# Attention rounds of the last hybrid layer and the second block, issued in pairs

## The edit

In the second hybrid layer (L = 1) and in the second block's attention the loop takes two rounds at a time: transposes of both, scores of the two that follow, values of both, then the projections that had been spread over the two rounds. ScalarE's and VectorE's lists are put in the same order; the scaling of round 1 moves ahead of the copies of round 0. In the second block VectorE does one half of a modulation before the scaling of the next two rounds and one after it, and the row maxima of the first mLSTM head come after the copies of rounds 6 and 7. The first hybrid layer keeps its order. The diff, cut to the paired parts:

```diff
@@ TensorE, hybrid layer
-                for p in range(len(rounds)):
-                    nsa_transposes(p)
-                    if p + 2 < len(rounds):
-                        nsa_scores(p + 2)
-                    if p:
-                        nsa_values(p - 1)
-                    if p in gate_after[L]:
-                        gate_columns_t(gate_after[L].index(p) + 1)
...
+                def paired_rounds():
+
+                    for p in range(0, len(rounds), 2):
+                        nsa_transposes(p)
+                        nsa_transposes(p + 1)
+                        if p == 6:
+                            mixed_transposes(1)
+                            first_rows(1)
+                            first_rows(2)
+                        else:
+                            nsa_scores(p + 2)
+                            nsa_scores(p + 3)
+                        nsa_values(p)
+                        nsa_values(p + 1)
+                        if p == 0:
+                            gate_columns_t(1)
+                            gate_columns_t(2)
+                        elif p == 2:
+                            gate_columns_t(3)
                             pe.wait_ge(sem("ctx_columns"), 2)
+                            for n in range(4):
                                 context(n)
+                        elif p == 4:
+                            for n in range(4, 8):
+                                context(n)
+                            mixed_transposes(0)
+                            first_rows(0)
@@ TensorE, second block's attention
-            for p in range(len(rounds)):
+            for p in range(0, len(rounds), 2):
                 if p:
                     attn_transposes(p)
-                if p + 2 < len(rounds):
-                    attn_scores(p + 2)
-                if p:
-                    attn_values(p - 1)
-                if 1 <= p < 7:
-                    branch_gate(2 * p - 2)
-                    branch_gate(2 * p - 1)
+                attn_transposes(p + 1)
                 if p == 6:
...
-                if p == 7:
+                else:
+                    attn_scores(p + 2)
+                    attn_scores(p + 3)
+                attn_values(p)
+                if p == 6:
                     mlstm_scores(0)
-            branch_gate(12)
-            attn_values(len(rounds) - 1)
+                    branch_gate(12)
+                attn_values(p + 1)
+                if p < 6:
+                    for n in range(4):
+                        branch_gate(2 * p + n)
@@ VectorE, hybrid layer
+                def paired_rounds():
+
+                    nsa_scale(1)
+                    for p in range(0, len(rounds), 2):
+                        prob_columns(p)
+                        prob_columns(p + 1)
+                        if p < 6:
+                            nsa_max(p + 2)
+                            nsa_max(p + 3)
+                        if p == 0:
+                            centre(0)
...
+                        if p < 6:
+                            nsa_scale(p + 2)
+                            nsa_scale(p + 3)
@@ VectorE, second block's attention
             attn_max(1)
-            for p in range(len(rounds)):
+            attn_scale(1)
+
+            def attn_columns(p):
                 bank = full(dve, ("aT_", 2 * p + 1))
                 free(dve.tensor_copy(softT[:, p % 2, 512:1024], bank[:, :]), ("aT_", 2 * p + 1))
-                if p + 1 < len(rounds):
-                    attn_scale(p + 1)
-                if p + 2 < len(rounds):
+
+            for p in range(0, len(rounds), 2):
+                attn_columns(p)
+                attn_columns(p + 1)
+                if p < 6:
                     attn_max(p + 2)
-                modulation(8 + p // 2, (2 * (p % 2), 2 * (p % 2) + 1))
+                    attn_max(p + 3)
                 if p == 4:
                     attn_out()
                 if p == 6:
                     taken(dve, ("fc",))
                     row_maxima(0)
+                modulation(8 + p // 2, (0, 1))
+                if p < 6:
+                    attn_scale(p + 2)
+                    attn_scale(p + 3)
+                modulation(8 + p // 2, (2, 3))
```

More of the change, by code:

```diff
@@ L809, in _, with first_layer_rounds @@
                         taken(pe, ("cT", L, t, half))
-                for p in range(len(rounds)):
-                    nsa_transposes(p)
-                    if p + 2 < len(rounds):
-                        nsa_scores(p + 2)
-                    if p:
-                        nsa_values(p - 1)
-                    if p in gate_after[L]:
-                        gate_columns_t(gate_after[L].index(p) + 1)
-                    if L == DEPTH - 1 and p >= 2:
-                        if p == 2:
+                def first_layer_rounds():
+                    for p in range(len(rounds)):
+                        nsa_transposes(p)
+                        if p + 2 < len(rounds):
+                            nsa_scores(p + 2)
+                        if p:
+                            nsa_values(p - 1)
+                        if p in gate_after[0]:
+                            gate_columns_t(gate_after[0].index(p) + 1)
+                        if p == 4:
+                            mixed_transposes(0)
+                        if p == 7:
+                            mixed_transposes(1)
+                        if p >= 5:
+                            first_rows(p - 5)
+                    nsa_values(len(rounds) - 1)
@@ L821, in _ @@
                             pe.wait_ge(sem("ctx_columns"), 2)
-                        for n in (2 * p - 4, 2 * p - 3):
-                            if n < 8:
+                            for n in range(4):
                                 context(n)
-                    if p == 4:
-                        mixed_transposes(0)
-                    if p == 7:
[L828 to L831, removed]
+                        elif p == 4:
+                            for n in range(4, 8):
+                                context(n)
+                            mixed_transposes(0)
+                            first_rows(0)
@@ L832, in _ @@
+                paired_rounds() if L else first_layer_rounds()
                 first_rows(3)
@@ L981, in _ @@
                         taken(pe, ("mq", j))
-                if p == 7:
-                    mlstm_scores(0)
-            branch_gate(12)
-            attn_values(len(rounds) - 1)
+                else:
[3 more added lines that the diff above has]
+                if p == 6:
+                    mlstm_scores(0)
+                    branch_gate(12)
[3 more added lines that the diff above has]
+                        branch_gate(2 * p + n)
             def between(n):
@@ L1371, in _, with prob_columns, mixed_columns @@
                 gate_tanh(0)
-                for p in range(len(rounds)):
+                def prob_columns(p, groups):
                     n = 2 * (rounds[p][0] + 1) * P
-                    for g in range(2 if L == 0 else 1):
+                    for g in range(groups):
                         bank = full(act, ("nT", L, 2 * p + g))
                         free(copy(of_pair(probsT, p, g), bank[:, 0:n]), ("nT", L, 2 * p + g))
-                    if p + 2 < len(rounds):
[L1378 to L1384, removed]
+                def mixed_columns(t):
+                    bank = full(act, ("yT", L, t))
+                    free(copy(yT[:, 0:2, t * P:(t + 1) * P],
+                              bank[:, 0:2 * P].rearrange("p (j s) -> p j s", j=2)), ("yT", L, t))
@@ new lines, in first_layer_rounds @@
+                def first_layer_rounds():
+                    for p in range(len(rounds)):
+                        prob_columns(p, 2)
+                        if p + 2 < len(rounds):
+                            exps(p + 2)
+                        if p in gate_after[0]:
+                            gate_tanh(gate_after[0].index(p) + 1)
+                        if p in (4, 7):
+                            mixed_columns(rounds[p][1] // 3)
+                def paired_rounds():
+                    for p in range(0, len(rounds), 2):
+                        prob_columns(p, 1)
+                        prob_columns(p + 1, 1)
+                        if p == 6:
+                            mixed_columns(1)
+                        else:
+                            exps(p + 2)
+                            exps(p + 3)
+                        if p == 0:
+                            context_columns(0)
+                            context_columns(1)
+                            gate_tanh(1)
+                            gate_tanh(2)
+                        elif p == 2:
+                            gate_tanh(3)
@@ L1386, in _ @@
                             act.wait_ge(sem("y_lru"), DEPTH)
-                        for n in (2 * p - 4, 2 * p - 3):
-                            if n < 8:
+                            for n in range(4):
                                 context(n)
```

(69 more changed lines are left out.)

## The computation

```python
def first_block(x, ...):
    for l in range(DEPTH):                      # DEPTH = 2
        x = hybrid_layer(x, ...)                # y_ret | y_nsa | y_lru, @ w_out, layer norm

def nsa(...):                                   # 8 heads in 2 groups
    ...
    o_c = jnp.einsum('bgrqn,bgnd->bgrqd', p_c.astype(dt), vc)
    ...
    return gb[..., 0:1] * o_c + gb[..., 1:2] * o_s + gb[..., 2:3] * o_w

def _attn_branch(...):                          # 8 query heads, 2 key heads, softmax with a sink
    a_lat = _window_attention(ql, kl, vl, kc, vc, sink)

def merge(m, a, gates):
    g_m, g_a = jnp.split(gates, 2, axis=-1)
    return (jax.nn.sigmoid(g_m) * (m @ w_bm) + jax.nn.sigmoid(g_a) * (a @ w_ba)) @ w_out

x = x + g1 * y_lat
x = x + g2 * _peer(...)                         # gathered expert rows
```

## The kernel as it stood

| what | us |
|---|---|
| time, median of 3 (1279.1 to 1283.16) | 1282.09 |
| span of the profiled execution | 1278.0 |
| busy TensorE matmul | 1144.9 (90%) |
| busy VectorE | 860.1 (67%) |
| busy ScalarE | 311.8 (24%) |
| busy GpSimd | 329.6 (26%) |

### Profiler output for the unedited kernel

How to read it: one execution, slowest core, us unless ns; L and a number is a source line. 1 busy time by engine, 2 the same in 40 slices (tenths; PEclk the granted TensorE clock), 3 DMA queues, 4 the chain that set the end, 5 groups by cost and what they waited for, 6 DMA issues and landing times.

```text
span 1278.0 us, 14904 instructions
## 1 busy us (share of the span) xinstructions
PE 1144.9 (90%) x5224; PEld 702.7 (55%) x5224; DVE 860.1 (67%) x2305; ACT 311.8 (24%) x1005; POOL 329.6 (26%) x285
## 2 busy tenths in 40 slices
PE   8999999999999999999999989899786877777777
PEld 5876758767855677887656444445232323222222
DVE  2747735375545687873788777778778777777655
ACT  0125300234211133330232222222222222222222
POOL 0000000000001000000334544556644544545430
PEclk9999999999999999999999999999999999999999
DMA  8771156842343567533899999999999999999995
GB/s 335 312 264 67 67 197 225 298 170 87 121 197 136 211 213 265 206 145 129 347 425 424 422 424 425 423 425 424 423 422 424 424 423 423 423 424 424 422 424 208
DMA packets 54826, 391.27 MB, mean 306 GB/s; under 512 B 8120, under 2 KB 10680, under 8 KB 15840
## 3 DMA queue, kind: packets, MB, share of 16 engines
q0 software_dynamic: 37792, 269.63, 50.8%
q1 hardware_dynamic: 16960, 120.68, 25.1%
HBM read 389.22 MB, written 1.07 MB: 305 GB/s over the span
## 4 chain that ended last, share of the span: by engine, by line
PE 51%; DMA 35%; DVE 10%; ACT 2%; issue 2%; POOL 0%; SPq 0%; DVEq 0%; ACTq 0%
PE bank L548 15%; DMA arena<-peer_uv_in,arena 14%; PE bank L542 13%; PE bank L1123 9%; DMA wring<-peer_uv_in,arena 9%; DMA const<-peer_uv_in,arena 5%; DMA hT<-peer_uv_in,arena 5%; PE bank L954 2%; PE bank L1034 2%; DMA wring<-w_in 2%; PE bank L577 2%; DVE arena L1592 2%; PE bank L614 1%; PE bank L600 1%; PE bank L770 1%
## 5 line engine op out<-in xcount | busy, mean ns | idle before, releaser
L1123 PE MATMUL bank<-arena 128*128 128x512 f32 x464 | 220.3, 609 | 50.4 <-ACT arena L1559 50.1
L548 PE MATMUL bank<-hT,wring 128*128 128x256 f32 (+1 forms) x1344 | 245.0, 341 | 1.3 <-ACT arena L1345 0.8
L548 PEld LDWEIGHTS bank<-hT,wring 128*128 128x128 f32 x1344 | 216.3, 191 | 35.0 <-issue 13.5
L1123 PE MATMUL bank<-wring,arena 128*128 128x512 f32 x336 | 160.2, 612 | 37.0 <-ACT arena L1559 35.3
L2413 POOL DMA_INDIRECT arena<-peer_uv_in,arena x114 | 139.3, 1222 | 164.0 <-PE bank L1123 140.4
L2308 DVE CUSTOM_DVE_ANT_0 arena<-arena 128x1024 f32<-128x1024 f32 x116 | 141.5, 1222 | 55.6 <-DMA arena<-peer_uv_in,arena 55.3
L1123 PEld LDWEIGHTS bank<-arena 128*128 128x128 f32 x464 | 84.6, 192 | 167.6 <-issue 87.5
L2378 POOL TENSOR_TENSOR small<-small,const 128x1 f32<-128x1 f32 (+3 forms) x18 | 16.1, 897 | 576.7 <-DVEq L1604 260.9
L1123 PEld LDWEIGHTS bank<-wring,arena 128*128 128x128 f32 x336 | 61.9, 193 | 124.5 <-issue 65.8
L2308 DVE CUSTOM_DVE_ANT_0 wring<-wring,arena 128x1024 f32<-128x1024 f32 x84 | 102.5, 1222 | 41.3 <-DMA wring<-peer_uv_in,arena 39.3
L2413 POOL DMA_INDIRECT wring<-peer_uv_in,arena x84 | 99.2, 1181 | 92.1 <-PE bank L1123 83.9
(11 more groups left out here) (238 smaller groups left out, 1347.0 us busy)
## 6 DMA issues: line engine op xcount, KB each, us to landing
wring<-w_in SPq DMA_DIRECT2D x22, 2048.0 KB, 10.0
wring<-ada_in SPq DMA_DIRECT2D x12, 2048.0 KB, 8.3
wring<-wo_in SPq DMA_DIRECT2D x5, 2048.0 KB, 7.8
wring<-cmp_in SPq DMA_DIRECT2D x2, 2048.0 KB, 7.7
wring<-br_in SPq DMA_DIRECT2D x2, 2048.0 KB, 8.6
arena<-pq_in SPq DMA_DIRECT2D x2, 2048.0 KB, 9.8
wring<-pq_in SPq DMA_DIRECT2D x2, 2048.0 KB, 9.1
wring<-w1b_in SPq DMA_DIRECT2D x2, 1120.0 KB, 7.4
```

What stands on the lines that cost most here:

```text
L548: ins = pe.matmul(bank[:, at:at + n_tok], w[:, k, col:col + P], rhs[:, k, :], start=(k == 0), stop=(k == KC - 1))
L1123: ins = pe.matmul(sums_of[half][:, :], diag[:, at % NDIAG, :], v_row[slot_of[at]][:, half * 512:(half + 1) * 512], start=(n == 0), stop=(n ...
```

## Forecast, written ahead of the run

The prediction took TensorE, at full clock, to bound the kernel where the change acts. Its terms: 1282.1 - 2.4 (fewer changes) + 2 (hybrid start) + 5 (attention end) + 1 (late weights) - 2 (hidden), about 1286 us; range 1278 to 1292.

## Measured

New time over old: 1.0065, so slower.

The changed kernel takes 1290.05 us (median of 4, 1287.48 to 1293.51) beside 1281.89 us for the kernel before (median of 4, one run more than in the table of before): a ratio of 1.0065, interval 1.0047 to 1.0083. It is slower by 8.2 us by the medians and 8.3 us by the ratio. The profiled execution has a span of 1285.4 us beside 1278.0; its rounds happened to begin 0.94 us earlier in the span, so its spans, too, are 8.3 us apart from the rounds on (1004.94 beside 996.60 us).

What follows compares the result with a forecast made beforehand.

Steps and rivals of the forecast that it cites:

- the clock: Where the change acts, TensorE was taken to be at full clock; no time was added for a lower clock.
- The wait at the second round's transposes in the hybrid layer: Start of the hybrid rounds: round 1's transposes wait for VectorE's scaling; about 2 us net of short waits removed.
- The largest term: End of the attention: row maxima and both modulation halves come before the mLSTM weights; nearly 5 us reaches the end.
- the strongest way to the other side: The mLSTM stage's other TensorE work absorbs late VectorE work, and fewer changes save more: 1278 us; faster given 0.21.
- The saving by fewer changes of work: In the paired rounds, halving TensorE's changes of work saves about 0.15 us times 16 rounds, 2.4 us.
- The term for late gate weights: Modulation slots are released later, and so the gate weights come later; may cost 1 us.
- The term for what the mLSTM stage would hide: Some of all the losses is hidden in the mLSTM stage: 2 us off.

Runs made afterwards that it cites:

- both repairs: Changed kernel with row maxima and half a modulation ahead of the last copies, and one gate projection back between the first two rounds' transposes: 1281.5 us.
- three kernels: Changed kernel, 1290.05 us; it with one gate projection back between the first two rounds, 1287.56 us; kernel before with row maxima and half a modulation late, 1290.12 us.
- the kernels with one repair: Changed kernel with either row maxima and half a modulation ahead of the last copies, 1285.5 us, or one gate projection back between the first two rounds, 1287.56 us.

## Afterwards

### Why the prediction was right or wrong

The direction was right and the measured 1290.05 us lie in the range of 1278 to 1292, but the loss was twice the forecast: 4 us were forecast (3.6 by its terms) and 8.3 measured.

The main cause is that TensorE has to wait at two places and runs at half clock behind each wait. At the start of the last hybrid layer's rounds, its own paired order asks for the transposes of the second round before VectorE has scaled that round: a wait of 3.62 us, and 3.1 us more at half clock. At the end of the second block's attention, VectorE's new order puts the row maxima and half a modulation behind the last transposes and so ahead of the mLSTM weights: a wait of 4.62 us instead of 0.33, and 1.6 us more at half clock. With both places mended, and the rounds still in pairs, the kernel took 1281.5 us beside 1281.49 (ratio 0.9996, 0.9981 to 1.0010).

- The step that failed is the clock. The prediction took TensorE to be at full clock throughout and priced each wait at its own length; the half clock behind the two waits was put at nothing and cost 3.1 + 1.6 = 4.7 us. That is as much as the whole forecast fell short (8.3 beside 3.6).
- The wait at the second round's transposes in the hybrid layer was named, with its cause, at 2 us net of short waits that pairing takes away. The wait was 3.62 us, and the short waits of before came to some 1.6, so this term held. With half of the 2.4 us that pairing was to save, the forecast for this stage was 0.8 us longer; it became 4.0 us longer, and the difference is the half clock, 3.1 us. With one gate projection put back between the two rounds' transposes, the stage was 4.1 us shorter.
- The largest term, row maxima and half a modulation coming behind the last transposes (nearly 5 us), was right in cause and near in size as far as the wait goes: 4.62 us instead of 0.33, so 4.3. That this order alone is enough was seen by putting it into the unpaired kernel: 1290.12 us, ratio 1.0060. It also rules out what the prediction named as the strongest way to the other side, that the mLSTM stage has other work to do first and absorbs the delay.
- The saving by fewer changes of work (forecast 2.4 us, 0.3 us for two rounds) was real. Two rounds in the middle of the attention took 19.58 us instead of 20.12, so 0.54 us. Over the whole attention it was less than four times that: 4.3 us of further waiting made it 3.0 us longer, which leaves 1.3 us, near the 1.2 that the forecast has for four pairs.
- The term for late gate weights (1 us) came to nothing: TensorE waited 0.51 us for them, about as before (0.46 us).
- The term for what the mLSTM stage would hide (2 us off) was too large. Where its first transposes ran at full clock, this stage with the merge took 93.69 us, before as with both repairs. Half clocks of 1.6, 1.5 and 2.6 us in three kernels made it 0.96, 0.87 and 2.01 us longer, so it hid 0.6 us each time. The profile before had it to read: TensorE's idle time there before the first three mLSTM transposes was 0.33, 0 and 0.36 us. An engine with so little idle time can make up little of a delay.

That the forecast is off by just the half clock is luck. The 1.4 us not hidden and 0.4 us in the last stage stand against the 1 us of late weights that didn't come and the 0.7 us that the largest wait was shorter, and these misses cancel.

"TensorE: Matmul & The Clock Gate" of the Trainium skill, under "What's actually happening", says that a gate holds TensorE at half clock by default and that activity releases it. The trace agrees, with 0.51 and 0.50 behind the two idle stretches and 1.00 away from them in these stages. With that rule the prediction would have had a reason to add a term to each of the two waits it named. Waits of 1.65 and 1.69 us, in the kernels with one repair, cost no clock at all.

### What to carry to other kernels

Where one engine is bound nearly without a gap, grouping its work saves little (0.54 us for two rounds here), while every other engine's list must be walked through for what now stands behind the last event of a group: what had filled an idle stretch may have become the chain. And what the bound engine now asks for earlier must be ready earlier. Price a wait of a bound TensorE at its own length and at what the clock costs after it, which here added from a third of the wait to a little more than the whole of it where the wait was 3.6 us or longer. And count on a later stage to hide a delay only as far as its rows show idle time of the bound engine.

### What the runs showed that was not expected

The cost of the half clock did not grow with the wait. After 4.62 us of idle time it was 1.6 us and after 5.60 us 2.6. After 3.62 us it was 3.1 us in the changed kernel, and 4.1 us at the same place of the kernel that had only the row maxima put ahead of the last copies; that is the 0.9 us by which its hybrid rounds were longer (77.97 beside 77.03 us). In these last two the clock fell at different points of the work: in the changed kernel about 1.3 us after TensorE had taken up work again (284.68 us, lower level from 286 to about 293), in the other while it was still idle (work from 287.47 us, lower level until about 296). After waits of 1.65 and 1.69 us the granted clock stayed at 1.00. What decides when it falls and how long it stays low was not tried.
